# Moving the rotation of queries and keys from GpSimd to VectorE, with other reorderings in the attention stage

## The diff under test

- The rotation of q and k (`pool_head`) goes from GpSimd's program to VectorE's (`dve_rope`), at steps 4 and 6 of each head's seven half-steps; it stood at steps 3 and 5.
- The turning of a finished head's output on TensorE stands at the end of the same attention positions, not at their beginning; its copy out of PSUM is done by VectorE for even heads and by ScalarE for odd ones (all were ScalarE's).
- VectorE's first part of the scan's setup stands at half-step 34, not 30. TensorE's part, which waits for it, stands at 34 before and after.
- At the start ScalarE copies a turned tile of the norm one step earlier in its order (squares 0, 1, copies of tile 0, square 2, ...), GpSimd issues the small loads ahead of the norm's roots, the first weight block waits for its whole chunk, and the rest of the constants is loaded one chunk earlier.
- VectorE waits for both tables at step 3 of head 0.

```diff
...
@@ -471,8 +471,7 @@
     for i, (width, pieces) in enumerate(mix):
-
-        count[f"ring{i % 3}"] += 16 * (len(pieces) - (i == 0))
+        count[f"ring{i % 3}"] += 16 * len(pieces)
         mix_in.append((s[f"ring{i % 3}"], count[f"ring{i % 3}"]))
@@ -527,7 +526,7 @@
             dst = cols3(ring[i % RING], src.shape[1], width)[:, :, c0:c0 + n]
-            sp.dma_start(dst, src).then_inc(s["block0" if i == c0 == 0 else f"ring{i % RING}"], 16)
+            sp.dma_start(dst, src).then_inc(s[f"ring{i % RING}"], 16)
 
@@ -545,7 +544,7 @@
             sp_chunk(i)
-            if i == 1:
+            if i == 0:
                 sp.dma_start(C[:, early:ncc], t["consts"][:, early:ncc]).then_inc(s["consts"], 16)
@@ -705,12 +704,6 @@
     def pe_attention(n):
-        if n >= 8 and n % 4 == 0:
-            h = n // 4 - 2
-            b = bank(2)
-            pe.wait_ge(*at("at", 4 * h + 4))
-            pe_turn4(b, lambda i: ats[h % 3][:, i, :]).then_inc(s["hT"], 1)
-            held[2] = at("attA", h + 1)
         if 0 <= n - 2 < 32:
@@ -740,6 +733,12 @@
                 held[4 + c] = at("smax", 2 * n + c + 1)
+        if n >= 5 and (n - 5) % 4 == 3:
+            h = (n - 5) // 4
+            b = bank(2)
+            pe.wait_ge(*at("at", 4 * h + 4))
+            pe_turn4(b, lambda i: ats[h % 3][:, i, :]).then_inc(s["hT"], 1)
+            held[2] = at("attV", h // 2 + 1) if h % 2 == 0 else at("attA", h // 2 + 1)
 
@@ -1241,7 +1240,7 @@
         i = block_at(n)[0]
-        a.wait_ge(*(at("block0", 16) if n == 0 else mix_in[i]))
+        a.wait_ge(*mix_in[i])
         if n >= 4:
@@ -1249,17 +1248,16 @@
         a.dma_start(nrow_mix[:, :], t["norm_mix_w"].to_broadcast([128, D])).then_inc(s["nrow"], 16)
-        for n in range(NT + 2):
-            if n < NT:
-                a.wait_ge(*at(f"xa{n}", 16))
-                a.activation(XN[:, n, :], X[:, n, :], ACT.Square, scale=1.0 / 32,
-                             accum_out=st[:, 8 + n:9 + n]).then_inc(s[f"ssq{n}"], 1)
-            if n > 1:
-                tt = n - 2
+        for tt in range(NT + 1):
+            if tt < NT:
+                a.wait_ge(*at(f"xa{tt}", 16))
+                a.activation(XN[:, tt, :], X[:, tt, :], ACT.Square, scale=1.0 / 32,
+                             accum_out=st[:, 8 + tt:9 + tt]).then_inc(s[f"ssq{tt}"], 1)
+            if tt > 0:
                 for i in range(2):
-                    a.wait_ge(*at("xT", 2 * tt + i + 1))
-                    a.copy(hTh[:, i * 4:i * 4 + 4, tt * 128:tt * 128 + 128],
-                           banks[2 * tt + i][:, :].rearrange("p (k c) -> p k c", k=4)).then_inc(s["hth"], 1)
+                    a.wait_ge(*at("xT", 2 * tt - 2 + i + 1))
+                    a.copy(hTh[:, i * 4:i * 4 + 4, (tt - 1) * 128:tt * 128],
+                           banks[2 * tt - 2 + i][:, :].rearrange("p (k c) -> p k c", k=4)).then_inc(s["hth"], 1)
         for n in range(3):
@@ -1291,10 +1289,6 @@
     def act_attention(n):
-        if n >= 8 and n % 4 == 0:
-            h = n // 4 - 2
-            a.wait_ge(*at("hT", h + 1))
-            a.activation(attT[:, h, :], banks[2][:, :], ACT.Copy, scale=col("subln_w")).then_inc(s["attA"], 1)
         if 0 <= n - 2 < 32:
@@ -1315,6 +1309,10 @@
             m.then_inc(s["ex"], 1)
+        if n >= 5 and (n - 5) % 8 == 7:
+            h = (n - 5) // 4
+            a.wait_ge(*at("hT", h + 1))
+            a.activation(attT[:, h, :], banks[2][:, :], ACT.Copy, scale=col("subln_w")).then_inc(s["attA"], 1)
 
@@ -1410,7 +1408,7 @@
             if n == 76:
-                a.wait_ge(*at("attA", 8))
+                a.wait_ge(*at("attV", 4))
                 for i in range(2):
@@ -1732,7 +1730,19 @@
 
+    def dve_rope(h, j):
+        dst = (qs, ks)[j][h % 2]
+        if h >= 2 and j == 0:
+            v.wait_ge(*at("sc", 8 * h - 8))
+        v.wait_ge(*at("raw", 3 * h + j + 1))
+        v.tensor_tensor(dst[:, :], raws[j][:, :], cosT[:, :], MUL)
+        v.wait_ge(*at(("halfq", "halfk")[j], 64 * h + 64))
+        vs(v.tensor_tensor(pqs[j][:, :], pqs[j][:, :], sinT[:, :], MUL))
+        v.tensor_tensor(dst[:, :], dst[:, :], pqs[j][:, :], ADD).then_inc(s["rope"], 1)
+
     def dve_head(h, step):
+        if step in (4, 6):
+            dve_rope(h, step // 2 - 2)
         if step in (0, 2, 4):
@@ -1761,6 +1771,10 @@
                             MUL).then_inc(s["at"], 1)
+        if n >= 5 and (n - 5) % 8 == 3:
+            h = (n - 5) // 4
+            v.wait_ge(*at("hT", h + 1))
+            v.tensor_scalar(attT[:, h, :], banks[2][:, :], col("subln_w"), None, MUL).then_inc(s["attV"], 1)
 
@@ -2053,13 +2067,13 @@
                 dve_angles(1)
+            if step == 3:
+                v.wait_ge(*at("rot", 2))
         dve_vectors()
...
                 dve_head(1 + n // 7, n % 7)
-                if n == 30:
-                    dve_steps_setup(0)
-                if n >= 36 and n % 2 == 0:
+                if n >= 34 and n % 2 == 0:
                     dve_steps_setup((n - 34) // 2)
@@ -2405,22 +2419,6 @@
 
-    def pool_head(h, step):
-
-        if step not in (3, 5):
-            return
-        j = (step - 3) // 2
-        dst = (qs, ks)[j][h % 2]
-        if h == 0 and j == 0:
-            g.wait_ge(*at("rot", 2))
-        if h >= 2 and j == 0:
-            g.wait_ge(*at("sc", 8 * h - 8))
-        g.wait_ge(*at("raw", 3 * h + j + 1))
-        g.tensor_tensor(dst[:, :], raws[j][:, :], cosT[:, :], MUL)
-        g.wait_ge(*at(("halfq", "halfk")[j], 64 * h + 64))
-        gs(g.tensor_tensor(pqs[j][:, :], pqs[j][:, :], sinT[:, :], MUL))
-        g.tensor_tensor(dst[:, :], dst[:, :], pqs[j][:, :], ADD).then_inc(s["rope"], 1)
-
     def pool_scan(gr, n):
@@ -2451,21 +2449,14 @@
         g.dma_start(posi[:, :], t["positions"].to_broadcast([128, S])).then_inc(s["bcast"], 16)
+        for name, n in SCALARS:
+            g.dma_start(scv(name), t[name].to_broadcast([128, n])).then_inc(s["bcast"], 16)
+        g.dma_start(wdt[:, :, :], wview("w_in", 9216, 32)).then_inc(s["wdt"], 16)
         g.wait_ge(*at("ident", 16))
...
             pool_rstd(st[:, 12 + tt:13 + tt], st[:, 8 + tt:9 + tt], 1e-6, "rs1")
-        for name, n in SCALARS:
-            g.dma_start(scv(name), t[name].to_broadcast([128, n])).then_inc(s["bcast"], 16)
-        g.dma_start(wdt[:, :, :], wview("w_in", 9216, 32)).then_inc(s["wdt"], 16)
-        for step in range(7):
-            pool_head(0, step)
-        for side, n in merged(49, 28):
-            if side == 0:
-                pool_head(1 + n // 7, n % 7)
-            else:
-                pool_attention(n)
-        for n in range(28, 37):
+        for n in range(37):
             pool_attention(n)
```

More of the change, by code:

```diff
@@ L201 @@
     "nrow", 16), ("cy0", "xa0", 16), ("cy1", "xa1", 16), ("cy2", "xa2", 16), ("cy3", "xa3", 16), ("q4", "vT", 8),
[1 row of a table removed]
[1 row of a table added]
 )
 SEMS = (
-    "E", "L", "R", "act", "am", "ang", "at", "ath", "atl", "attA", "bcast", "bi0", "bi1", "block0", "cb", "cbm",
+    "E", "L", "R", "act", "am", "ang", "at", "ath", "atl", "attA", "attV", "bcast", "bi0", "bi1", "cb", "cbm",
     "consts", "cv", "dve", "e_dm", "e_gm", "e_hT", "e_hc", "e_hd", "e_sg", "e_um", "e_xT", "e_xc", "e_yc", "em",
```

## The program it belongs to

```python
h = rms_norm(x, norm_mix_w, 1e-6)
proj = h @ w_in                       # 1024 x 11296 columns
q, k, v, z, xbc, dt_raw, gate_a, gate_s = split(proj)
q, k = apply_rotary(q, cos, sin), apply_rotary(k, cos, sin)   # 8 heads x 2 x 64
lam = exp(sum(lambda_q1 * lambda_k1)) - exp(sum(lambda_q2 * lambda_k2)) + 0.2
# per head, causal, two softmaxes of the same head:
weights = probs[0] - lam * probs[1]
att = rms_norm(weights @ v, subln_w, 1e-5) * 0.8
ssd = ssd_branch(z, xbc, dt_raw, ...)  # state-space scan, 8 groups
x = x + (sigmoid(gate_a) * (att @ w_branch_attn) + sigmoid(gate_s) * (ssd @ w_branch_ssd)) @ w_out
x = x + hierarchical_moe(rms_norm(x, norm_ffn_w, 1e-6), ...)   # 64 experts, top 2
# the second block (four kinds of attention and an MLP) follows
```

## The kernel as it stood

| | before |
|---|---|
| time, median of 3 runs (range) | 2655.49 us (2647.74 to 2656.17) |
| profiled execution: time / span | 2647.74 us / 2646.4 us |
| granted TensorE clock, mean | 0.962 |
| TensorE matmul (PE) busy over the span | 2327.1 us (88%) |
| VectorE (DVE) / ScalarE (ACT) / GpSimd (POOL) busy | 959.2 / 710.0 / 425.7 us |
| 60 to 180 us: PE / DVE / POOL busy | 118.97 / 77.81 / 59.20 us of 120 |
| 30 to 60 us: PE / DVE / POOL busy, granted clock | 23.28 / 17.27 / 9.02 us of 30, 0.83 |

### Profiler output for the unedited kernel

One profiled execution on the slowest core, in us unless ns is written; L12 is line 12 of the kernel. 1 busy time (PEld: TensorE's weight loads), 2 busy tenths in 40 slices (PEclk: granted clock), 3 DMA queues, 4 the chain that ended last, 5 costly groups with the idle time before them and its releaser, 6 DMA issues.

```text
span 2646.4 us, 31497 instructions
## 1 busy us (share of the span) xinstructions
PE 2327.1 (88%) x12644; PEld 1691.3 (64%) x12644; DVE 959.2 (36%) x1891; ACT 710.0 (27%) x1371; POOL 425.7 (16%) x509
## 2 busy tenths in 40 slices
PE   6998999999899978988888887888859878999999
PEld 5776777777788745554444444444438757788887
DVE  4667566666422241111001001001035566442442
ACT  4546444554422010000000000000023347232230
POOL 3453222222200011111111111111113110000000
PEclk8999999999999988999999999999979879999999
DMA  6331223222433658999999999999971200122221
GB/s 171 92 80 56 64 83 93 64 75 85 159 128 127 232 188 352 424 425 425 424 424 425 425 425 424 425 425 425 426 283 62 84 25 33 64 96 96 96 97 62
DMA packets 144693, 566.95 MB, mean 214 GB/s; under 512 B 15032, under 2 KB 75860, under 8 KB 119968
## 3 DMA queue, kind: packets, MB, share of 16 engines
q1 hardware_dynamic: 127392, 533.20, 51.1%
q0 software_dynamic: 16288, 28.98, 3.2%
q10 hardware_dynamic: 864, 2.69, 0.3%
HBM read 554.30 MB, written 31.46 MB: 221 GB/s over the span
## 4 chain that ended last, share of the span: by engine, by line
PE 41%; DMA 28%; DVE 3%; issue 1%; ACT 1%; POOL 0%; POOLq 0%; DVEq 0%; ACTq 0%; SPq 0%
DMA ringx<-in_w_expert_gate 16%; DMA ringx<-in_w_expert_up 9%; PE ps L653 9%; PE ps L655 9%; PE ps L654 9%; PE ps L986 6%; PE ps L898 2%; PE ps L1006 2%; DMA ringx<-in_w_expert_down 2%; PE ps L1113 1%; PE ps L646 1%; PE ps L1135 1%; DVE s L2253 0%; PE ps L1123 0%; PE ps L1161 0%
## 5 line engine op out<-in xcount | busy, mean ns | idle before, releaser
L2100 DVE TENSOR_TENSOR hid<-ps,sg 128x256 f32<-128x256 f32 x64 | 27.2, 425 | 835.3 <-issue 817.7
L653 PE MATMUL ps<-hTh,hb 128*128 128x512 f32 x704 | 306.0, 435 | 4.8 <-DVE ringr L1679 3.0
L986 PE MATMUL ps<-ringx,gxT 128*64 128x256 f32 x2080 | 252.6, 394 | 58.5 <-DMA ringx<-in_w_expert_up 44.9
L655 PE MATMUL ps<-hTh,ringr 128*128 128x512 f32 x704 | 284.0, 403 | 0.0
L654 PE MATMUL ps<-hTl,hb 128*128 128x512 f32 x704 | 283.2, 402 | 0.0
L986 PEld LDWEIGHTS ps<-ringx,gxT 128*64 128x64 f32 x2080 | 169.9, 136 | 147.2 <-issue 89.6
L1485 ACT COPY ys<-ps 128x512 f32<-128x512 f32 x64 | 37.5, 586 | 630.1 <-PE ps L1006 630.1
L986 PE MATMUL ps<-ring,gxT 128*64 128x256 f32 x1344 | 160.7, 390 | 34.0 <-DMA ring<-in_w_expert_up 20.7
L1679 DVE TENSOR_TENSOR ringr<-ring,hb 128x1024 fp32r<-128x1024 f32 x112 | 146.7, 1312 | 94.5 <-ACT hb L1247 94.5
L653 PEld LDWEIGHTS ps<-hTh,hb 128*128 128x128 f32 x704 | 138.1, 196 | 51.3 <-issue 19.0
L986 PEld LDWEIGHTS ps<-ring,gxT 128*64 128x64 f32 x1344 | 109.8, 134 | 92.7 <-issue 58.2
(11 more groups left out here) (453 smaller groups left out, 4164.6 us busy)
## 6 DMA issues: line engine op xcount, KB each, us to landing
ringx<-in_w_expert_up SPq DMA_DIRECT2D x43, 2048.0 KB, 41.2
ringx<-in_w_expert_gate SPq DMA_DIRECT2D x22, 2048.0 KB, 41.3
ringx<-in_w_expert_down SPq DMA_DIRECT2D x22, 2048.0 KB, 41.0
ring<-in_w_expert_down SPq DMA_DIRECT2D x21, 2048.0 KB
ring<-in_w_expert_gate SPq DMA_DIRECT2D x21, 2048.0 KB
ring<-in_w_expert_up SPq DMA_DIRECT2D x21, 2048.0 KB
ringy<-in_w_expert_down SPq DMA_DIRECT2D x21, 2048.0 KB, 40.9
ringy<-in_w_expert_gate SPq DMA_DIRECT2D x21, 2048.0 KB, 41.3
```

The costliest lines, as they stand in the source:

```text
L653: pe.matmul(o, lh, rh, start=start and n == 0, stop=False)
L655: m = pe.matmul(o, ll, rh, start=False, stop=stop and n == len(ks_) - 1)
L986: m = pe.matmul(b[c * 64:c * 64 + 64, 0:256].rearrange("p (n j) -> p n j", j=2), gxTs[e % 2][:, k % 4, k // 4 * 64:k // 4 * 64 + 64], w4[: ...
```

## Measured

The kernel now needs 1.1% more time.

| | before | after |
|---|---|---|
| time, median of 4 runs (range) | 2654.89 us (2647.74 to 2656.17) | 2681.09 us (2680.16 to 2685.45) |
| ratio to before, 95% interval | | 1.0107 (1.0087 to 1.0129) |
| profiled execution: time / span | 2647.74 / 2646.4 us | 2679.73 / 2678.4 us |
| VectorE / GpSimd busy | 959.2 / 425.7 us | 968.3 / 357.0 us |

The kernel is 26 us slower by the medians, outside the predicted range of 2645 to 2674 us. The two traces part mostly in the first 270 us: the first scores of the last head stand at 264.24 us, they were at 235.53, which is 28.7 us. The first transposes of the experts start at 1003.82 us before and at 1035.72 us after; that is 31.9 us, and the spans differ by 32.0 us, so what is lost up to there reaches the end whole.

A forecast was written before the change was run, and what follows sets the result against it. The prediction took TensorE to set the pace, so only its hold-ups count. Its terms, -6 + 6 + 8 less 3 us, gave +5 us, passing to the end: 2660 us, range 2645 to 2674.

The forecast's parts named there:

- The start: Up to the first scores: earlier loads and a shorter rotation on VectorE remove most waits and slow matmuls, about 6 us gained.
- The waits for rotated keys: Later heads, between last softmax step and next first scores: TensorE waits about 1 us for each of six heads, 6 us lost.
- The setup: At position 34 TensorE waits some 7 us for VectorE's part of the setup, plus 1 us for the clock: 8 us lost.
- Waits that vanish with GpSimd's traffic: Earlier waits of TensorE on VectorE that disappear once GpSimd's traffic is gone: 3 us gained.

## Review

### Why the prediction was wrong

The prediction was a sum of four terms, +5 us in all: a gain of 6 us at the start, 6 us lost in waits for rotated keys, 8 us lost at the scan's setup, and 3 us gained from earlier waits on VectorE. The kernel lost 26 us (ratio 1.0107, 1.0087 to 1.0129).

**The main cause had no term.** The change moves the turning of a finished head's output from the beginning to the end of its attention position, and the copy out of PSUM to the end of the position on VectorE or ScalarE. The turned block sits in PSUM bank 2, and TensorE's very next work, turning the values of the head whose scores it has just made, wants bank 2. So TensorE waits out the rest of the position on the copying engine: 11.4 us in three waits on VectorE, 3.9 us in two on ScalarE, with matmuls at the lower granted clock behind them (0.50 from 161 to 165 us). With only this part undone the kernel took 2656.79 us, ratio 1.0002 (0.9983 to 1.0021). With the copies left late but the block in bank 3, it took 2653.31 us, ratio 1.0010 (0.9994 to 1.0026), beside 2649.22 us of the kernel before. The prediction asked when TensorE is held up, but named neither this move nor who needs the bank next: the step that failed is this term, put at nothing without a reason, and it measured about 24 us.

**VectorE's load did not make these waits.** Moved alone, with the rotation left on GpSimd, the turning still cost 0.72% (0.44 to 1.00%), with 13.1 us of waits on the copies. Within the change it costs 1.05%; whether load adds the rest is not told apart by the intervals.

**The start was right.** Forecast: the first projection 4 us later, and 6 us gained after it. The first projection starts at 25.86 us, it was 21.89; the scores of the second head, which come ahead of any moved turning, at 71.15 us, they were 77.40: 6.25 us earlier. The wait of 4.92 us for the first rotated keys became 1.20 us, and the granted clock from 30 to 60 us rose from 0.83 to 1.00. Part of the way there is that the small loads come earlier: VectorE went on at 26.76 us, not 30.21.

**The waits for rotated keys had the right size, 7.5 against 6 us, but that was luck in good part: not all of it belongs to the rotation.** Forecast was about 1 us for each of six heads. With the turning put back ahead of the scores the waits fell to 2.6 us. In that kernel a head takes 25.37 us from scores to scores (96.17 to 121.54 us), before the change 24.87 us (102.27 to 127.14 us): the rotation on VectorE costs TensorE half a microsecond for such a head. With the turning moved it takes 30.61 us (96.52 to 127.13 us).

**The setup was right.** 7 us of waiting and 1 us of clock were forecast for the place where TensorE waits for VectorE's part of the scan's setup; the wait is 7.43 us, and with the setup alone put back 7.5 us came back by the medians, 9 us by the ratios.

**Waits that vanish with GpSimd's traffic: the speeding up came, the gain did not.** VectorE's making of the low parts fell from 1645 ns to 1218 ns on average (40 to 235 us; the row of the changed kernel):

```profile
L1677 DVE TENSOR_TENSOR ringr<-ring,hb 128x1024 fp32r<-128x1024 f32 x20 | 24.4, 1218 | 0.0
```

The Trainium skill, page "SBUF — State Buffer", section "Who interferes with whom", says that a VectorE instruction with two inputs in SBUF contends with a GpSimd instruction that reads SBUF. The trace agrees, with 1645 ns on average beside GpSimd's rotation and 1218 ns without it; before the change the operation at 86.08 us took 2.13 us while GpSimd rotated, and the one at 76.28 us, with no rotation beside it, 1.22 us. But TensorE had waited only 2.5 us for head outputs and 1.4 us for weights before, and with the turning put back those waits are still 1.6 and 2.3 us: the 3 us of the prediction were not there to gain.

With turning and setup both put back, the rest of the change came out at 2648.63 us, ratio 0.9977 (0.9962 to 0.9992). So the moved rotation and the new start together gain about 6 us, which the two other parts turn into a loss of 26 us. How that gain divides was read from the traces and not run apart: in that kernel the second head's scores come 6.80 us earlier than before the change and the last head's 4.91 us earlier, so the later rotations take back about 1.9 us. The share of the lower clock in the loss was not run apart either from the waits that precede it.

### What to carry to other kernels

When an operation moves within an engine's order, look up its buffer's next user, not only its inputs: here the same late copies cost TensorE 1.9 us of waits in one PSUM bank and 15.3 us in another, and the kernels differ by about 26 us by their ratios. Keep the drain of a shared bank ahead of an engine's long work, or give it a bank whose next user comes later. The Trainium skill, page "Perfetto Trace Analysis", section "Matmuls" under "Optimizing Tensor Performance", asks to rotate independent matmul groups through different banks so that one is emptied while the next is computed. The traces agree, with waits of 15.3 us in the shared bank and 1.9 us in another. And give every moved line of a diff a term in the sum, be it zero with its reason: two of the terms that stood here were near, and the one left out decided.

### What was not expected of the hardware

Short waits of TensorE were followed by the lower clock in some places and not in others. In the kernel before with only the turning moved, the wait of 2.64 us at 103.88 us was followed by a granted clock of 0.57 from 104 to 108 us, and that of 1.70 us at 132.02 us by 1.00 (the stretch from 127 to 157 us). From scores to scores the head with the former took 29.08 us (100.16 to 129.24 us), that with the latter 26.53 us (129.24 to 155.77 us): 0.94 us more of waiting went with 2.55 us more of time. In the changed kernel the wait of 2.17 us at 130.38 us was followed by 0.66 from 130 to 135 us; there TensorE had also waited 1.13 us for rotated keys, at 127.13 us.
